# A two-layer hybrid trunk on one core: row products for the next layer's modulation, norms in chunks, and identity products in TensorE's waits

**Trace summary.** The page is one execution under the profiler, slowest core; times in us unless marked ns, Lnnn a source line. Parts: engine busy times, 40 slices in busy tenths (PEclk is TensorE's granted clock), DMA queues, the critical chain, the costliest instruction groups (busy, mean ns, idle before and its releaser), DMA issues.

```text
span 1863.5 us, 28228 instructions
## 1 busy us (share of the span) xinstructions
PE 1640.2 (88%) x11471; PEld 1203.3 (65%) x11471; DVE 628.6 (34%) x1104; ACT 361.1 (19%) x655; POOL 170.2 (9%) x56
## 2 busy tenths in 40 slices
PE   2896599799999999999977965997999999999995
PEld 1685597666666666666546855876666666666664
DVE  4586765411111111111225858654111111111112
ACT  1021101122222222222120311011222222222212
POOL 0006920000000000000000069100000000000000
PEclk8998799799999999999998987997999999999998
DMA  9694301289999999996658842012999999999951
GB/s 385 234 333 151 102 23 46 91 362 416 417 409 388 403 393 398 382 399 245 241 185 308 311 158 91 23 46 91 405 416 417 406 387 401 397 392 400 400 200 81
DMA packets 128042, 528.05 MB, mean 283 GB/s; under 512 B 11302, under 2 KB 51052, under 8 KB 86380
## 3 DMA queue, kind: packets, MB, share of 16 engines
q1 hardware_dynamic: 123808, 525.47, 71.8%
q10 hardware_dynamic: 4172, 1.68, 0.4%
HBM read 526.07 MB, written 1.05 MB: 283 GB/s over the span
## 4 chain that ended last, share of the span: by engine, by line
PE 81%; DVE 8%; DMA 5%; ACT 3%; issue 1%; ACTq 1%; SPq 0%; PEld 0%; DVEq 0%; PEldq 0%
PE bank L1179 80%; ACT scratch L493 3%; DMA ring<-in_w_in 2%; DMA scratch<-in_w_ada 2%; PE bank L1182 1%; DMA ring<-in_we_up 1%; DVE scratch L912 1%; DVE scratch L881 1%; ACTq L521 1%; DVE scratch L933 1%; DVE scratch L930 1%; DVE scratch L931 1%; DVE hT L744 1%; DVE hT L739 0%; DVE scratch L886 0%
## 5 line engine op out<-in xcount | busy, mean ns | idle before, releaser
L1179 PE MATMUL bank<-scratch 128*64 128x256 f32 (+6 forms) x4104 | 522.0, 378 | 74.9 <-DVE scratch L933 37.5
L1179 PEld LDWEIGHTS bank<-scratch 128*64 128x64 f32 (+2 forms) x4104 | 344.8, 160 | 238.8 <-issue 80.6
L1179 PE MATMUL bank<-ring,scratch 128*64 128x256 f32 (+1 forms) x2800 | 380.7, 427 | 4.9 <-DMA ring<-in_we_up 3.4
L493 ACT COPY scratch<-bank 128x512 f32<-128x512 f32 (+3 forms) x291 | 161.5, 561 | 1027.0 <-PE bank L1179 982.0
L1179 PEld LDWEIGHTS bank<-ring,scratch 128*64 128x64 f32 x2800 | 199.6, 138 | 166.1 <-issue 82.7
L1179 PE MATMUL bank<-hT,ring 128*128 128x256 f32 x1184 | 264.2, 383 | 27.3 <-DVE hT L744 20.1
L1179 PEld LDWEIGHTS bank<-hT,ring 128*128 128x128 f32 x1184 | 226.3, 192 | 62.3 <-issue 20.8
L1100 DVE SCALAR_TENSOR_TENSOR y_lower<-bank,scratch,y_upper 128x512 fp32r<-128x512 f32 x128 | 96.1, 751 | 358.8 <-ACT y_upper L661 358.8
L1090 DVE TENSOR_REDUCE scratch<-bank 64x1 f32<-64x2 f32 x64 | 9.7, 151 | 392.0 <-PE bank L1179 392.0
L661 ACT ACTIVATE y_upper<-bank,scratch 128x512 fp32r<-128x512 f32 x128 | 87.9, 687 | 268.1 <-PE bank L1179 268.1
L1179 PE MATMUL bank<-onehots_turned,y_upper 128*128 128x256 f32 x512 | 126.1, 284 | 3.1 <-DVE y_lower L1100 3.1
(11 more groups left out here) (204 smaller groups left out, 1074.8 us busy)
## 6 DMA issues: line engine op xcount, KB each, us to landing
ring<-in_we_gate SPq DMA_DIRECT2D x70, 1024.0 KB, 8.1
ring<-in_we_up SPq DMA_DIRECT2D x70, 1024.0 KB, 12.0
ring<-in_we_down SPq DMA_DIRECT2D x70, 1024.0 KB, 9.6
scratch<-in_we_gate SPq DMA_DIRECT2D x64, 1024.0 KB, 8.5
scratch<-in_we_up SPq DMA_DIRECT2D x64, 1024.0 KB, 12.5
scratch<-in_we_down SPq DMA_DIRECT2D x64, 1024.0 KB, 10.1
ring<-in_w_ada SPq DMA_DIRECT2D x48, 1024.0 KB, 9.8
ring<-in_w_in SPq DMA_DIRECT2D x24, 1024.0 KB, 9.1
```

The lines of the kernel that those rows point to most:

```text
L493: nc.scalar.copy(out_, in_).then_inc(S[told], 1)
L1179: return nc.tensor.matmul(out_, lhsT, rhs, start=start, stop=stop, **kw)
```

**Timings so far.**

| | before |
|---|---|
| time, median of 3 | 1866.98 us (1865.96 to 1870.83) |
| the profiled execution | 1865.55 us, span 1863.5 us |
| TensorE busy | 1640.2 us, 88% |
| VectorE, ScalarE, GpSimd busy | 628.6, 361.1, 170.2 us |
| chain that ended last | PE 81%, DVE 8%, DMA 5%, ACT 3% of the span |
| HBM read | 526.07 MB, 283 GB/s over the span |

**Task.**

```python
def rms_norm(x, g):
    y = x * lax.rsqrt(jnp.mean(x * x, -1, keepdims=True) + NORM_EPS)
    return y * g

mod = jnp.einsum('bd,ldm->lbm', jax.nn.silu(c), w_ada) + b_ada[:, None, :]   # c: 1 x 1024, w_ada: 2 x 1024 x 6144
for l in range(2):
    shift1, scale1, gate1, shift2, scale2, gate2 = jnp.split(mod[l][:, None, :], 6, axis=-1)
    h = rms_norm(x, norm1_g[l]) * (1.0 + scale1) + shift1
    p = h @ w_in[l]                                       # 1024 -> 3200
    y_rwkv, y_ret, y_pool = rwkv7(p), retention(p), pool(p)
    x = x + gate1 * (concat(y_rwkv, y_ret, y_pool) @ w_out[l])
    h = rms_norm(x, norm2_g[l]) * (1.0 + scale2) + shift2
    x = x + gate2 * moe_ffn(h, ...)                       # 64 experts of 1024 -> 256 -> 1024, one shared
return rms_norm(x, final_g)
```

**Change tried.** The next layer's modulation is made by TensorE: eight weight blocks, eight 128x32-by-128x256 products each, in bank 6, with the column of silu(c) in `crow`; GpSimd keeps the pooling alone. The squares are made chunk by chunk as `xT` is updated, and their sums go into the same loop on TensorE; scaling (VectorE) and modulation (now ScalarE) go chunk by chunk too, and the product behind a norm starts with the first chunk. The statistics of the first norm of a layer and of the final norm are made ahead of the meeting of the engines, those of the first layer while the first modulation is summed. `keep_busy` multiplies the identity by itself into a bank that is free, with its result unused: 12, 8, 6, 14, 12 and 6 products at six places of a layer. The last copies are shared by ScalarE and VectorE, and the output leaves in four transfers.

```diff
...
 N_MOD = 16
-N_PE = N_MIX - N_MOD - 8
+N_PE = N_MIX - N_MOD
...
         nextsum = hT.rearrange("p k t -> p (k t)")
@@ -257,7 +258,7 @@
...
-                        elif kind == "next":
-                            sp.wait_ge(S["next_used"], m + 1)
                         else:
-                            sp.wait_ge(mix_used, l * N_PE + {"in": 0, "out": N_IN, "shared": N_IN + N_OUT}[kind] + m + 1)
+                            before = {"in": 0, "next": N_IN, "out": N_IN + 8, "shared": N_IN + 8 + N_OUT}[kind]
+                            sp.wait_ge(mix_used, l * N_PE + before + m + 1)
...
-                                    sp.wait_ge(S["x_updated"], 1)
+                                    sp.wait_ge(S["sumsq_ready"], 1)
...
@@ -419,33 +419,24 @@
                 sp.sem_clear(range(first[0], first[1] + 1))
                 sp.sem_inc(cleared, 1)
 
-            for n in range(NT):
-                sp.wait_ge(S["store_copied"], 2 * n + 2)
-                sp.dma_start(out[0, n * P:(n + 1) * P, :], xtok[:, n, :]).then_inc(S["stored"], 16)
-            sp.wait_ge(S["stored"], 16 * NT)
+            for b in range(4):
+                sp.wait_ge(S[("store_copied", "store_copied_too")[b % 2]], b // 2 + 1)
+                sp.dma_start(out[0, b // 2 * P:b // 2 * P + P, b % 2 * 512:b % 2 * 512 + 512],
+                             xtok[:, b // 2, b % 2 * 512:b % 2 * 512 + 512]).then_inc(S["stored"], 16)
+            sp.wait_ge(S["stored"], 16 * 4)
 
 
         @block.gpsimd
         def _(pool):
             with pool.Fori(0, L) as l:
 
-                pool.wait_ge(mix_used, l * N_PE + N_IN)
-                for m in range(8):
-                    w = mix_wait(pool, l, "next", m)
-                    pool.sem_inc(S["sync_steps"], 1)
-                    if m == 0:
-                        nc.gpsimd.tensor_scalar(nextsum, w, ccol[:, 0:1], None, ALU.mult).then_inc(S["next_used"], 1)
-                    else:
-                        nc.gpsimd.tensor_scalar(w, w, ccol[:, m:m + 1], None, ALU.mult).then_inc(gchain, 1)
-                        pool.wait_ge(gchain, m)
-                        nc.gpsimd.tensor_tensor(nextsum, w, nextsum, ALU.add).then_inc(S["next_used"], 1)
+                pool.wait_ge(S["p_copied"], N_IN)
                 nc.gpsimd.memset(wsumA[:, :, 0:8], 0.0).then_inc(gchain, 1)
                 nc.gpsimd.memset(wsumB[:, :, 0:8], 0.0).then_inc(gchain, 1)
-                pool.wait_ge(S["p_copied"], N_IN)
-                pool.wait_ge(gchain, 9)
+                pool.wait_ge(gchain, 2)
                 u = pT[:, PL:PL + 2, 1:T + 1]
                 nc.gpsimd.tensor_tensor(wsumA[:, :, 8:], u, pT[:, PL:PL + 2, 0:T], ALU.add).then_inc(gchain, 1)
-                n, src, dst = 10, wsumA, wsumB
...
+            nc.scalar.activation(sh[:, 0:DC, :], xT[:, :, :], ACT.Square).then_inc(S["first_squares"], 1)
+            act.wait_ge(S["first_mean"], 1)
+            root(rstd[:, :], "first_rms")
+
+            def square(c, told):
+
+                act.wait_ge(S["x_updated"], told)
+                nc.scalar.activation((sh if told <= DC else hT)[:, c, :], xT[:, c, :], ACT.Square)\
+                  .then_inc(S["squares_ready"], 1)
+
+            def modulate(k):
+
+                for c in range(DC):
+                    act.wait_ge(S["normed"], DC * k + c + 1)
+                    nc.scalar.activation(hT[:, c, :], hT[:, c, :], ACT.Identity, scale=gs[:, k, c:c + 1],
+                                         bias=modv[:, 24 * k + c:24 * k + c + 1]).then_inc(S["h_ready"], 1)
...
-            copy(modr, bank[1][:, 0:T], "next_handed")
...
-                nc.scalar.activation(sh[:, 0:DC, :], xT[:, :, :], ACT.Square).then_inc(S["squares_ready"], 1)
+                modulate(0)
...
-                act.wait_ge(S["mean_ready"], 1)
-                root(rstd[:, :], "rms_ready")
...
+                act.wait_ge(S["next_handed"], l * 4 + 5)
+                copy(nextr, bank[6][:, 0:T], "next_handed")
+                act.wait_ge(S["next_handed"], l * 4 + 7)
+                turned_sums(6, T, 2, nextmod).then_inc(S["next_handed"], 1)
...
                 nc.scalar.activation(sh[:, 6:9, :], pT[:, RG:RG + 3, 1:T + 1], ACT.Tanh, scale=0.5)\
                     .then_inc(S["gate_tanh"], 1)
 
-                act.wait_ge(S["next_handed"], l * 4 + 5)
-                copy(modr, bank[3][:, 0:T], "next_handed")
                 for n in range(NT):
                     act.wait_ge(S["x_full"], n + 1)
                     copy(xsb, bank[(4, 7)[n]][:, 0:384], "x_copied")
                     act.wait_ge(S["u_full"], n + 1)
                     copy(utok[:, n, :], bank[(5, 4)[n]][:, 0:384], "u_copied")
-                    if n == 0:
-                        act.wait_ge(S["next_handed"], l * 4 + 7)
-                        turned_sums(3, T, 2, nextmod).then_inc(S["next_handed"], 1)
                 for n in range(NT):
...
-                act.wait_ge(S["x_updated"], 1)
-                nc.scalar.activation(hT[:, :, :], xT[:, :, :], ACT.Square).then_inc(S["squares_ready"], 1)
-                act.wait_ge(S["mean_ready"], 2)
+                for k in range(DC):
+                    square(k, k + 1)
+                act.wait_ge(S["mean_ready"], 1)
                 root(rstd[:, :], "rms_ready")
+                modulate(1)
...
+                for k in range(DC):
+                    square(k, DC + k + 1)
+                act.wait_ge(S["mean_ready"], 2)
+                root(rstd[:, :], "rms_ready")
                 layer_end(act, l)
-            nc.scalar.activation(hT[:, :, :], xT[:, :, :], ACT.Square).then_inc(S["fin_squares"], 1)
-            act.wait_ge(S["fin_mean"], 1)
-            root(rstd[:, :], "fin_rms")
-            for b in range(4):
...
+            def rms(count, b):
+
+                dve.wait_ge(S["sumsq_ready"], count)
+                tell(v.tensor_scalar(rstd[:, :], bank[b][:, 0:T], 1.0 / D, EPS, ALU.mult, ALU.add), "mean_ready")
+                dve.wait_ge(S["rms_ready"], count)
                 link(v.reciprocal(rstd[:, :], rstd[:, :]))
-                link(v.tensor_tensor(hT[:, :, :], xT[:, :, :], rstd[:, :].unsqueeze(1).to_broadcast([P, DC, T]), ALU.mult))
-
-            def modulate(k, told):
+
+            def normalise():
 
                 for c in range(DC):
-                    last = v.tensor_scalar(hT[:, c, :], hT[:, c, :], gs[:, k, c:c + 1],
-                                           modv[:, 24 * k + c:24 * k + c + 1], ALU.mult, ALU.add)
-                tell(last, told)
+                    tell(v.tensor_tensor(hT[:, c, :], xT[:, c, :], rstd[:, :], ALU.mult), "normed")
...
+            v.memset(crow[:, :, :], 0.0)
...
+            v.tensor_scalar(crow[:, :, ROW_TILE - 1:ROW_TILE], small[:, 0:8].unsqueeze(2), 0.5, None, ALU.mult)
...
+                if k == 6:
+                    dve.wait_ge(S["first_sums"], 1)
+                    tell(v.tensor_scalar(rstd[:, :], bank[2][:, 0:T], 1.0 / D, EPS, ALU.mult, ALU.add), "first_mean")
             dve.wait_ge(S["silu_c"], 20 + DC)
+            dve.wait_ge(S["first_rms"], 1)
+            tell(v.reciprocal(rstd[:, :], rstd[:, :]), "silu_c")
+            dve.wait_ge(S["silu_c"], 21 + DC)
...
                 gains(0)
-                rms(1, 0)
-                modulate(0, "h_ready")
+                normalise()
...
+                    dve.wait_ge(mix_used, l * N_PE + N_IN + 8 + i + 1)
                     for j in range(2):
                         c = 2 * i + j
                         last = v.scalar_tensor_tensor(xT[:, c, :], bank[4 + i][:, j * T:j * T + T],
                                                       modv[:, 16 + c:17 + c], xT[:, c, :], ALU.mult, ALU.add)
-                tell(last, "x_updated")
-
-
-                rms(2, 1)
-                modulate(1, "h_ready")
+                        tell(last, "x_updated")
+
+
+                dve.wait_ge(S["x_updated"], DC)
+                rms(1, 0)
+                normalise()
...
                 for c in range(DC):
                     last = v.scalar_tensor_tensor(xT[:, c, :], bank[c // 2][:, c % 2 * T:c % 2 * T + T],
                                                   modv[:, 40 + c:41 + c], xT[:, c, :], ALU.mult, ALU.add)
-                link(last)
+                    tell(last, "x_updated")
+                rms(2, 4)
...
             chain[0] = 0
-            dve.wait_ge(S["fin_sums"], 1)
-            tell(v.tensor_scalar(rstd[:, :], bank[4][:, 0:T], 1.0 / D, EPS, ALU.mult, ALU.add), "fin_mean")
-            dve.wait_ge(S["fin_rms"], 1)
-            link(v.reciprocal(rstd[:, :], rstd[:, :]))
             for c in range(DC):
-                last = v.scalar_tensor_tensor(hT[:, c, :], xT[:, c, :], col("fg", c), rstd[:, :], ALU.mult, ALU.mult)
-            tell(last, "fin_scaled")
+                tell(v.scalar_tensor_tensor(hT[:, c, :], xT[:, c, :], col("fg", c), rstd[:, :], ALU.mult, ALU.mult),
+                     "fin_scaled")
+            for b in (1, 3):
```

(145 more changed lines are left out.)

5 lines of the change are left out of this document (removed).

**After the run.** The edit saved 5.6% of the run time.

The kernel with the change takes 1765.83 us (median of 4, 1760.83 to 1766.61) against 1868.88 us before: ratio 0.9444, 95% interval 0.942 to 0.9468. The profiled execution took 1765.09 us, its span is 1763.3 us.

The account below looks back on a forecast made before the run. TensorE was taken to set the end, but to wait for norms and for VectorE held by GpSimd. Terms of 46 and 52 us sum to 98: 1867 - 98 = 1769 us, range 1750 to 1792.

Parts of the forecast that it names:

- the two mixers: In both layers, TensorE takes over GpSimd's modulation sums: 23 us a layer, 46 us in all.
- shorter chains around the norms and at the end: Start of first layer 13 us, second norms twice 12, start of second layer 8, end 7: together 52 us.
- VectorE beside GpSimd: In 155 to 178 and 193 to 219 us, GpSimd's sums stretch the path by about 10 and 13 us a layer.
- the masks behind the scores: In 193 to 219 us: 14 us a layer gained, 1 for eight products removed later, 3 for higher clock.
- The rotary stretch ahead of the scores: In 155 to 178 us: 5 of 10 us counted as gain, since the last blocks need ring places that free late.
- The second norm: At each layer's second norm, 17 us with 6.30 of TensorE: falls by 9 us and 3 from clock, twice 12.
- The clock: A higher TensorE clock gives 3 us a layer in 193 to 219 us and 3 at the second norm.
- The start of the first layer: 17 us with 5.74 of TensorE there: falls by 13 us, as its statistics are ready before.
- The start of the second layer: 25 us there: falls by 8 us, since the statistics now delay the meeting and with it the weights.
- The end and the experts: The end, 25 us, falls by 7 us; the experts' loop should only move.
- The case for a slower kernel: VectorE stays stretched, TensorE's new work runs at low clock: 64 us against 50 from norms, about 1881 us; slower 0.02.

**Why the prediction was right in its sum, and where its terms were off.**

The forecast was 1769 us: 46 us from the two mixers, mostly because GpSimd's sums no longer hold VectorE, and 52 from shorter chains around the norms and at the end, with some clock in both. Measured: 1765.83 us against 1868.88.

**The main cause.** The largest single cause is that VectorE is no longer held by GpSimd's sums: about 39 of the 103 us. The gain has three parts, which the kernels between give in this order: moving the next layer's sums from GpSimd to TensorE takes off 38.9 us (1867.53 to 1828.65), the norms in chunks with their statistics ahead of the meeting, and the end, another 38.9 (to 1789.72 without identity products), and the identity products 23.9 (to 1765.83). The middle part is a difference of two kernels; it was not run alone. The first part comes from GpSimd's load on VectorE: with fifteen GpSimd instructions of the old size put back, their result unused, into the changed kernel, it took 1804.38 us, 38.6 more, and single VectorE instructions of 128x384 took 3.97 us instead of 0.55. TensorE did the same work in both, so its new products did not make this part. Its clock has a share as a consequence: it waits longer for VectorE, and in the second layer's stretch behind the scores it was granted 0.66 of full speed instead of 0.93.

**VectorE beside GpSimd: right.** I priced VectorE's instructions at 0.68 us each, and took 14 us a layer for the masks behind the scores, 1 for products removed later and 3 more from the clock. The stretch behind the scores fell by 18.5 us in the first layer (41.31 to 22.84) and 17.6 in the second; with the sums moved alone, scores to the inversion loop fell by 15.8 and 13.8. Two steps of the working were loose. At 0.68 us the 22 instructions there give 10 us, not the 13 or 14 that I took; nearly all of them are of 128x384 and take 0.48 to 0.56 us when nothing holds them. And the instruction of 0.68 us that I called alone ran inside a recorded GpSimd instruction (157.52 us plus 5.44); the size holds, as one of 128x512 with GpSimd idle takes 0.69 us in the changed kernel (155.50 us there). Only VectorE's instructions with two inputs in SBUF were stretched; those that read one from PSUM kept their length. Timeline before, second layer, GpSimd and VectorE:

```profile
1092.43 5.44 POOL L439 TENSOR_SCALAR ring<-ring,small 128x2048 f32<-128x2048 f32 x1
1108.38 4.52 POOL L441 TENSOR_TENSOR hT<-ring,hT 128x2048 f32<-128x2048 f32 x1
...
1092.85 3.83 DVE L881 TENSOR_TENSOR scratch<-scratch,con 128x512 f32<-128x512 f32 x1
1108.92 2.36 DVE L891 TENSOR_TENSOR scratch<-bank,con 128x384 f32<-128x384 f32 x4 [1.34 <-PE bank L1179]
```

The first VectorE instruction takes 3.83 us; the four that read PSUM take 0.59 each beside GpSimd, and the same 2.36 us together in the changed kernel, where GpSimd is idle (163.23 us).

The Trainium skill, page "SBUF — State Buffer", section "Who interferes with whom", says this of the read interface that VectorE and GpSimd share: a VectorE instruction with two SBUF inputs contends with a GpSimd instruction that reads SBUF, and the one that comes second blocks. By that rule, the trace agrees: 3.83 us with two SBUF inputs, 0.59 with one.

**The rotary stretch ahead of the scores: mis-sized.** I left 5 of 10 us there, since the last blocks need ring places that free late. The two traces show 3.0 and 3.5 us (73.14 to 70.10, 73.13 to 69.61), and with the sums moved alone nothing in the first layer: TensorE was ready for the scores at 177.91 us against 177.69. There its new products became the end of the stretch, with waits of 2.29 and 1.46 us for the last two blocks (1.25 and 1.51 in the changed kernel). Here a wait for VectorE, filled with new work, became a wait for the new work's own weights.

**The second norm: chain right, clock mis-sized.** I took 9 us a layer from the chain of engines that make the norm and 3 from the clock. The chain gave 9.6 and 9.3 us (16.07 to 6.48, 15.80 to 6.49). The clock gave 6.4 and 7.6 us in the stretch behind it (52.15 to 45.71, 53.33 to 45.72). It needs both parts of the change. Without identity products TensorE stands for 3.92 us ahead of the router's products, they take 7.09 us, and from there to the first gather of tokens for the experts it takes 38.9 us, no less than before (37.9). With the identity products in the old kernel, they end 4.67 us too early, the router's products take 7.09 us too, and that kernel gained 7 us in all instead of 24. With both parts the idle time is 0.80 us, the router's products take 4.11 us at a granted clock of 1.00, and router to gather 31.5. With the fourteen identity products ahead of the router alone, and none elsewhere, the kernel took 1776.33 us: 13.4 of the 23.9. The Trainium skill, page "TensorE: Matmul & The Clock Gate", section "What's actually happening", puts it as "activity releases the throttle"; the trace agrees, with 0.78 of full speed over router to gather without them and 1.00 with them.

**The start of the first layer: right.** 13 us forecast; 12.0 to the first projection (57.26 to 45.24) and 1.1 in the projections.

**The start of the second layer: mis-sized.** 8 us forecast, 4.7 measured: the projection starts 9.4 us earlier after the residual update (25.03 to 15.65), and the projections then take 4.7 us longer (48.10 to 52.80). The statistics now stand ahead of the meeting of the engines, and the first weights are issued behind it: 8.5 us after the start of the update (919.21 less 910.71), where it was 4.3 (965.24 less 960.91). I had named this, but allowed too little for it. In these projections TensorE now waits 9.9 us for `in_w_in`, where it was 4.1. Timeline of the changed kernel, one of the waits:

```profile
926.36 7.07 PE L1189 MATMUL bank<-hT,ring 128*128 128x256 f32 x32
...
936.80 7.17 PE L1189 MATMUL bank<-hT,ring 128*128 128x256 f32 x32 [3.38 <-DMA ring<-in_w_in]
```

This cause is read from the two traces; no kernel with the weights issued earlier was tried. What fits it is that without the 12 identity products at the start of a layer the projections began earlier and at a lower clock, and the time stayed where it was (1766.04 us).

**The end and the experts: right.** 7 us forecast at the end, 8.35 measured (25.00 to 16.65). The experts were forecast only to move: in the first layer they take 569.21 us before and after, in the second 519.92 and 520.84.

So the sum of 98 us came close to the measured 103 (100.2 between the two spans) partly because misses cancel: about 4 us too much for the two mixers (46 against 42) and 3 too much for the second layer's start, 9 too little for the two second norms. That they cancel is luck. The clock was the term most in error: 6 us a layer in the forecast, while the identity products, which act through it, are worth 12 us a layer by the kernel without them. The case for a slower kernel was priced low too: I gave all 58 identity products of a layer 17 us at the low clock, but the first 12 took 4.62 us (40.79 us in the changed kernel, granted 0.57 of full speed from 40.00 to 45.24), which would make 22 for 58.

**What to carry to other kernels.**

Before GpSimd is given work beside VectorE, look in the timeline at VectorE's instructions with two SBUF inputs: if equal ones differ in length, GpSimd may be holding them, and an engine with idle time may do the work cheaper. Unused products that fill TensorE's waits (the identity products) paid here where they reached up to the next real product and where what follows is bound by TensorE: with fourteen of them the router's products behind took 4.11 us when 0.8 us of idle time was left, and 7.09 when they ended 4.7 us early; twelve others, ahead of projections that wait for weights, gave nothing. One profiled execution is not enough to place a gain of 3 us: executions of the same instructions up to the first layer's scores differed by 3.6. When a chain ahead of a barrier is lengthened to shorten the one behind it, look at what is issued behind the barrier, here the next layer's weights.

**What the runs showed of the hardware.**

A VectorE instruction of 128x384 with both inputs in SBUF took 0.55 us alone and 3.87 to 4.87 us beside GpSimd's of 3.6 to 6.1 us; the held one ended about 0.4 us after GpSimd's two-input instructions (182.02 + 3.97 against 181.97 + 3.60). Beside GpSimd's one-input instructions it ended before their recorded end (186.02 + 3.95 against 185.67 + 5.62), and VectorE's next ones ran at 0.55 us ahead of that end. In the changed kernel GpSimd's pooling runs beside the rotary work and holds it a little: the instruction that takes 0.68 us took 1.75 and 1.05 (150.97 and 154.42 us), not on the path, as TensorE waits for weights there. Without identity products the router's products came behind 3.92 us without work, and the granted clock was 0.64 of full speed over the 14.2 us from their start, a mean of the two levels (1.2 and 2.4 GHz); with them they came behind 0.80 us, and the clock was 1.00. In the changed kernel's stretch behind the scores, where TensorE's single waits are at most about 1.5 us, it was granted 0.80 in the first layer and 0.93 in the second (1048.77 to 1072.27). I had not expected this, and its cause is open.
